# Row normalisation and the first mLSTM pass in one block, tile by tile

## What was changed

The normalisation block is gone; its work stands in the mLSTM block, and each engine's list interleaves it with the first pass. The first six tiles are normalised ahead; after that each unit of the first pass has one tile in front of it, six tiles ahead of the unit's number. The square sum stays on ScalarE (it carries 1/1024 in its scale); VectorE adds epsilon; GpSimd raises to the power of -1/2 and scales the tile; the eight transposes go into one bank and leave it in one VectorE instruction. Weights are issued by GpSimd between tiles, in the order of their use. The tile buffers lie in memory of the second pass. The memory's keys and values are computed after the second group of 512 tokens, the gate weights' product after the first.

```diff
+        @block.gpsimd   # SyncE loads the tiles as before, four ahead
+            for k in range(NTILE):
+                load_weights(k)
+                pool.wait_ge(n_ms, k + 1)
+                pool.tensor_tensor(out=rs(k), in0=rs(k), in1=mhalf[:, 0:1], op=ALU.pow).then_inc(n_rs, 1)
+                pool.wait_ge(n_rs, k + 1)
+                pool.tensor_scalar(out=xnb[k % 3], in0=xtb[k % 4], scalar1=rs(k), scalar2=1.0, op0=ALU.mult,
+                                   op1=ALU.mult).then_inc(n_xn, 1)
...
+            def turn_rows(k):
+                pe.wait_ge(n_xn, k + 1)
+                if k >= 4:
+                    pe.wait_ge(n_ev, k - 3)
+                o = ps[4 + k % 4][:].bitcast(BF16)
+                for c in range(8):
+                    t = pe.transpose(out=o[:, c * 128:(c + 1) * 128], in_=xnb[k % 3][:, c * 128:(c + 1) * 128],
+                                     identity=ident_bf[:])
+                t.then_inc(n_tr, 1)
...
+            pe.wait_ge(n_const, 1)
+            for k in range(6):
+                turn_rows(k)
+            pe.wait_ge(n_wx, 128)
             for b in range(NB):
+                pe.wait_ge(n_ev, 6 + 4 * b)
                 for h in range(4):
+                    if 4 * b + h + 6 < NTILE:
+                        turn_rows(4 * b + h + 6)
                     project(("xm", 4 * b + h), lambda c: wm_bf[:, c, h * 128:(h + 1) * 128],
                             lambda c: hT[:, c, b * 512:(b + 1) * 512])
+                if b == 0:
+                    gate_weights()
+                if b == 1:
+                    memory_kv()
                 if b >= 1:
                     gates(b - 1)
...
+            def square(k):
+                act.wait_ge(n_x[k % 4], 16 * (k // 4 + 1))
+                if k >= 3:
+                    act.wait_ge(n_tr, k - 2)
+                act.activation(out=xnb[k % 3], in_=xtb[k % 4], func=AF.Square, scale=1.0 / 32,
+                               accum_out=ss(k)).then_inc(n_sq, 1)
+            for k in range(7):
+                square(k)
             for b in range(NB):
                 for h in range(4):
                     n = 4 * b + h
+                    if n + 7 < NTILE:
+                        square(n + 7)
                     if n >= 2:
                         silu_conv((n - 2) // 4, (n - 2) % 4)
...
+            def mean_square(k):
+                dve.wait_ge(n_sq, k + 1)
+                if k >= 4:
+                    dve.wait_ge(n_xn, k - 3)
+                dve.tensor_scalar(out=rs(k), in0=ss(k), scalar1=EPS, scalar2=None, op0=ALU.add).then_inc(n_ms, 1)
+
+            def turned(k):
+                dve.wait_ge(n_tr, k + 1)
+                dst, t0, g0 = (memT, k * 128, G_MEM) if k < 2 else (hT, (k - 2) * 128, G_X)
+                dve.tensor_tensor(out=dst[:, :, t0:t0 + 128],
+                                  in0=ps[4 + k % 4][:].bitcast(BF16).rearrange("p (c t) -> p c t", t=128),
+                                  in1=part[:, g0:g0 + 8].unsqueeze(2).to_broadcast([128, 8, 128]), op=ALU.mult).then_inc(n_ev, 1)
...
+            for k in range(6):
+                mean_square(k)
+                turned(k)
             for b in range(NB):
+                if b == 1:
+                    gate_weights()
+                if b == 2:
+                    memory_values()
                 for h in range(4):
                     n = 4 * b + h
+                    if n + 6 < NTILE:
+                        mean_square(n + 6)
+                        turned(n + 6)
                     ca = caccb[n % 2]
                     dve.wait_ge(freed(("xm", n)), nth(("xm", n)))
                     for j in range(3):
```

More of the change, by code:

```diff
@@ L60, in build_nc @@
         mask_bf = sbuf(top, "mask_bf", [128, 128], BF16)
-        ones_bf = sbuf(top, "ones_bf", [128, 128], BF16)
         ident_bf = sbuf(top, "ident_bf", [128, 128], BF16)
@@ L68, in build_nc @@
         wm_bf = wm_cm.__enter__()
-        norm_stage(nc, top, sbuf, sem, ps, cst_d, par_d, wkv_v, win_v, mem_d, x_d, cstt, part,
-                   mask_bf, ones_bf, ident_bf, kmT, vm1, hT, wm_bf)
-        mlstm_stage(nc, sbuf, sem, ps, psw, (wq_d, wk_d, wv_d), wif_d, cstt, part, ident_bf, xmy, hT, wm_bf)
+        mlstm_stage(nc, sbuf, sem, ps, psw, (cst_d, par_d), (wkv_v, win_v, (wq_d, wk_d, wv_d), wif_d), (mem_d, x_d),
+                    cstt, part, (mask_bf, ident_bf), (kmT, vm1), xmy, hT, wm_bf)
         wm_cm.__exit__(None, None, None)
@@ L79, in build_nc, with mlstm_stage @@
     return nc
-def norm_stage(nc, top, sbuf, sem, ps, cst_d, par_d, wkv_v, win_v, mem_d, x_d, cstt, part,
-               mask_bf, ones_bf, ident_bf, kmT, vm1, hT, wm_bf):
+def mlstm_stage(nc, sbuf, sem, ps, psw, consts_d, weights_d, rows_d, cstt, part, small_bf, mem_kv, xmy, hT, wm_bf):
+    cst_d, par_d = consts_d
+    wkv_v, win_v, wqkv_d, wif_d = weights_d
+    mem_d, x_d = rows_d
+    mask_bf, ident_bf = small_bf
+    kmT, vm1 = mem_kv
     NTILE = 2 + NT
-    n_cst, n_wkv, n_wm = sem("n_cst"), sem("n_wkv"), sem("n_wm")
+    n_cst, n_const = sem("n_cst"), sem("n_const")
@@ L86, in norm_stage @@
     n_x = [sem("n_x%d" % i) for i in range(4)]
[L87 to L200, removed]
@@ L203, in mlstm_stage @@
-def mlstm_stage(nc, sbuf, sem, ps, psw, wqkv_d, wif_d, cstt, part, ident_bf, xmy, hT, wm_bf):
+    n_sq, n_ms, n_rs, n_xn, n_tr, n_ev = sem("n_sq"), sem("n_ms"), sem("n_rs"), sem("n_xn"), sem("n_tr"), sem("n_ev")
+    n_wx, n_wkv, n_wo = sem("n_wx"), sem("n_wkv"), sem("n_wo")
     ident, triu, m1c, ones_f = (cstt[:, 128 * i:128 * (i + 1)] for i in range(4))
@@ L210, in mlstm_stage @@
     m_conv, m_xcv = sem("m_conv"), sem("m_xcv")
-    m_wt, m_wtc, m_mg, m_mgc = sem("m_wt"), sem("m_wtc"), sem("m_mg"), sem("m_mgc")
+    m_kv = sem("m_kv")
     m_gate, m_gtok = sem("m_gate"), sem("m_gtok")
@@ L217, in mlstm_stage @@
     l_ln, l_xs, l_y = sem("l_ln"), sem("l_xs"), sem("l_y")
-    order = [("xm", 4 * b + h) for b in range(NB) for h in range(4)]
+    order = []
+    for b in range(NB):
+        order += [("xm", 4 * b + h) for h in range(4)]
+        if b == 0:
+            order += [("wt", 0), ("wt", 1), ("mg", 0)]
+        if b == 1:
+            order += [("km", 0), ("km", 1), ("vm", 0), ("vm", 1)]
     order += [(n, h) for h in range(4) for n in ("q", "kf")]
@@ L263, in mlstm_stage @@
         caccb = [zsb[0][:].rearrange("p h t -> p (h t)").bitcast(F32)[:, 512 * i:512 * (i + 1)] for i in range(2)]
-        ktb = [sbuf(es, "kt%d" % i, [128, 4, 128], BF16) for i in range(2)]
-        V2b = [sbuf(es, "V2_%d" % i, [128, 4, 129], BF16) for i in range(3)]
-        sqkb = [sbuf(es, "sqk%d" % i, [128, 4, 128], BF16) for i in range(2)]
+        scr = sbuf(es, "scr", [128, 4, 512], BF16)
+        ktb = [scr[:, i, :].rearrange("p (h d) -> p h d", d=128) for i in range(2)]
+        sqkb = [scr[:, 2 + i, :].rearrange("p (h d) -> p h d", d=128) for i in range(2)]
+        vc = sbuf(es, "vc", [128, 5 * 516], BF16)
+        vcv = [vc[:, 516 * i:516 * (i + 1)].rearrange("p (h d) -> p h d", d=129) for i in range(5)]
+        V2b, Cnbb = vcv[0:3], [vcv[4], vcv[3]]
         Cn = sbuf(es, "Cn", [128, 4, 129], F32)
-        Cnbb = [sbuf(es, "Cnb%d" % i, [128, 4, 129], BF16) for i in range(2)]
         hsb = [sbuf(es, "hs%d" % i, [128, 4, 128], F32) for i in range(3)]
@@ L271, in mlstm_stage, with wkv, row_tile, ss @@
         mhalf = sbuf(es, "mhalf", [128, 4], F32)
+        ssb = sbuf(es, "ssb", [128, 8], F32)
+        xtb = [t[:].rearrange("p h t -> p (h t)").bitcast(F32) for t in (kTb[1], zsb[1], scr)] + [vc[:, 0:2048].bitcast(F32)]
+        xnb = [t[:].rearrange("p h d -> p (h d)").bitcast(BF16) for t in hsb]
+        memT = xmy[:, 0, CX + 2048:CX + 4096].rearrange("p (c t) -> p c t", t=256)
+        def wkv(c, f0, f1):
+            return xcv[:, c // 2, 2048 + (c % 2) * 1024 + f0:2048 + (c % 2) * 1024 + f1]
+        def row_tile(k):
+            return mem_d[k * 128:(k + 1) * 128, :] if k < 2 else x_d[(k - 2) * 128:(k - 1) * 128, :]
+        def ss(k):
+            return ssb[:, 2 * (k % 4):2 * (k % 4) + 1]
+        def rs(k):
+            return ssb[:, 2 * (k % 4) + 1:2 * (k % 4) + 2]
         AB = [ps[4], ps[5]]
@@ L302, in nmr_of, with _ @@
             return smb[c % 2][:, 60:64]
+        @block.sync
+        def _(sp):
+            sp.dma_start(out=cstt[:], in_=cst_d[:, :]).then_inc(n_cst, 16)
+            sp.dma_start(out=part[:], in_=par_d[:, :]).then_inc(n_cst, 16)
+            for k in range(NTILE):
+                if k >= 4:
+                    sp.wait_ge(n_xn, k - 3)
+                sp.dma_start(out=xtb[k % 4], in_=row_tile(k)).then_inc(n_x[k % 4], 16)
         @block.gpsimd
         def _(pool):
-            for j in range(3):
-                pool.dma_start(out=wqkv[:, j, :, :], in_=wqkv_d[j].rearrange("h d e -> d h e")).then_inc(m_w, 16)
@@ L308, in _, with load_weights @@
-            pool.dma_start(out=wif_bf[:], in_=wif_d.rearrange("(j p) g -> p j g", p=128)).then_inc(m_w, 16)
+            pool.memset(mhalf[:], -0.5)
```

(113 more changed lines are left out.)

## What the kernel has to compute

```python
h = rmsnorm(x, norm_g)                        # x: (4096, 1024) per core
proj = h @ w_in                               # 1024 x 4608
x_m, o_m, z_m, q_d, k_d, v_d, z_d, q_c, z_c = split(proj)
x_cv = silu(causal_depthwise_conv(x_m, conv_w, conv_b))      # 4 taps, 512 channels
q, k, v = x_cv @ wq, x_cv @ wk, x_m @ wv      # per head, 4 heads of 128
gates = concat(q, k, v) @ w_if + b_if         # 8 gate values a token
h_t = mlstm_chunkwise(q, k, v, gates)         # 32 chunks of 128 tokens
y_m = (head_layernorm(sigmoid(o_m) * h_t) + skip * x_cv) * silu(z_m)
y_d = rmsnorm(diff_causal_attention(q_d, k_d, v_d)) * silu(z_d)
kv = rmsnorm(mem, mem_norm_g) @ w_mem_kv      # mem: (256, 1024)
y_c = softmax(q_c @ km) @ vm * silu(z_c)
out = rmsnorm(x + concat(y_m, y_d, y_c) @ w_out, final_g)
```

## Where the time went without the edit

| what | value |
| --- | --- |
| time, median of 3 runs | 1784.77 us (1784.08 to 1790.1) |
| the profiled execution: time, span of its slowest core | 1787.73 us, 1786.2 us |
| spans of the eight cores | 1772.5 to 1786.2 us |
| busy: TensorE, ScalarE, VectorE, GpSimd | 1401.7, 985.8, 855.2, 193.6 us |
| first VectorE copy of the gate columns (after the whole first pass) begins at | 219.66 us |
| granted TensorE clock, from 0 to 125 us in stretches of 25 us (TensorE busy 3.04 to 15.23 us of each) | 1.00 |
| the same from 125 to 150 us, 150 to 200 us, 200 to 225 us, 225 to 250 us | 0.80, 1.00, 0.80, 0.73 |
| bytes moved by DMA in the first four stretches of 25 us | 202, 235, 212, 215 GB/s |

### Profiler output for the unedited kernel

One profiled execution on the slowest core, in us unless ns is written; L12 is line 12 of the kernel. 1 busy time (PEld: TensorE's weight loads), 2 busy tenths in 40 slices (PEclk: granted clock), 3 DMA queues, 4 the chain that ended last, 5 costly groups with the idle time before them and its releaser, 6 DMA issues. The chain is left out here.

```text
span 1786.2 us, 34623 instructions; the slowest of 8 cores (1772.5 to 1786.2 us)
## 1 busy us (share of the span) xinstructions
PE 1401.7 (78%) x11364; PEld 788.1 (44%) x11364; DVE 855.2 (48%) x2353; ACT 985.8 (55%) x1592; POOL 193.6 (11%) x259
## 2 busy tenths in 40 slices
PE   1348766655655599998999999998996799919998
PEld 1233333333333355555555555555554344404443
DVE  2447845555557354325433353335423477714554
ACT  4856644444444166775777677776686466612222
POOL 1000013333334300010001000000001000010000
PEclk9999888899998799999999999999998899959999
DMA  9740000000000500020001100000000211064664
GB/s 216 218 104 1 1 1 1 1 1 1 1 1 1 48 1 2 2 25 1 2 2 14 12 2 1 2 2 1 2 2 6 21 13 13 1 138 136 208 201 154
DMA packets 46844, 69.66 MB, mean 39 GB/s; under 512 B 30160, under 2 KB 30288, under 8 KB 46672
## 3 DMA queue, kind: packets, MB, share of 16 engines
q1 hardware_dynamic: 14544, 52.34, 9.4%
q0 software_dynamic: 32128, 15.10, 7.6%
HBM read 65.75 MB, written 16.78 MB: 46 GB/s over the span
## 5 line engine op out<-in xcount | busy, mean ns | idle before, releaser
L966 ACT ACTIVATE pt<-psw 128x1024 bf16<-128x1024 f32 (+1 forms) x576 | 510.5, 964 | 179.9 <-PE psw L904 176.2
L921 PE MATMUL psw<-V,pt 128*128 128x129 bf16 x4224 | 344.7, 223 | 12.6 <-DVE osb L1019 6.2
L921 PEld LDWEIGHTS psw<-V,pt 128*128 128x128 bf16 x4224 | 243.1, 98 | 137.5 <-issue 132.3
L904 PE MATMUL psw<-qd,kd 64*128 64x512 bf16 (+3 forms) x1152 | 215.2, 368 | 5.8 <-ACT pt L966 2.4
L882 PE MATMUL psw<-hT,wd 128*128 128x512 bf16 x768 | 183.1, 383 | 15.0 <-POOL V L857 11.5
L367 PE MATMUL psw<-hT,wm_bf 128*128 128x512 bf16 x512 | 138.2, 420 | 52.8 <-DVE hs L743 42.9
L1137 PE MATMUL psw<-hT,wc 128*128 128x512 bf16 x512 | 123.8, 387 | 12.5 <-DMA wc<-w_in 11.8
L860 POOL TENSOR_TENSOR dsm<-dsm,dmhalf 128x4 f32<-128x4 f32 x32 | 32.2, 1008 | 735.5 <-DVE dsm L1046 735.5
L882 PEld LDWEIGHTS psw<-hT,wd 128*128 128x128 bf16 x768 | 71.3, 98 | 88.4 <-issue 20.1
L367 PEld LDWEIGHTS psw<-hT,wm_bf 128*128 128x128 bf16 x512 | 50.3, 105 | 122.2 <-issue 83.2
L904 PEld LDWEIGHTS psw<-qd,kd 64*128 64x128 bf16 x1152 | 59.5, 93 | 97.5 <-issue 50.3
(11 more groups left out here) (192 smaller groups left out, 2140.9 us busy)
## 6 DMA issues: line engine op xcount, KB each, us to landing
xt<-x SPq DMA_DIRECT2D x32, 512.0 KB, 4.6
hT<-x SPq DMA_DIRECT2D x32, 512.0 KB, 5.4
out<-hT SPq DMA_DIRECT2D x32, 512.0 KB, 3.7
wd<-w_in POOLq DMA_DIRECT2D x16, 256.0 KB, 10.2
wm_bf<-w_in POOLq DMA_DIRECT2D x8, 384.0 KB, 39.4
hT<-w_out POOLq DMA_DIRECT2D x12, 256.0 KB, 20.6
wkv_bf<-w_kv POOLq DMA_DIRECT2D x8, 256.0 KB, 16.9
wc<-w_in POOLq DMA_DIRECT2D x8, 256.0 KB, 8.3
```

Source lines behind the costliest of these rows:

```text
L904: x = pe.matmul(pair(s)[:, m, f:512], lhsT=kdb[h % 2][r, kb * 128:(kb + 1) * 128], rhs=qdb[(8 * h + g) % NQ][r, f:512], start=True, stop=T ...
L921: x = pe.matmul(ps[4 + a // 3][:, (a % 3) * 129:(a % 3 + 1) * 129], lhsT=ptb[s % NP][:, m, t * 128:(t + 1) * 128], rhs=V1b[h % 2][:, kb, : ...
L966: act.activation(out=ptb[s % NP][:, :, f:512], in_=pair(s)[:, :, f:512], func=AF.Exp).then_inc(d_exp, 1)
```

## On the chip

Slower: a run takes 7.0% more time than it did.

The changed kernel takes 1911.12 us (median of four runs), the kernel before 1784.42 us on the same chip: the ratio is 1.0696, 95% interval 1.0675 to 1.0717, slower by 127 us. One of the four runs took 2044.32 us, with cores 4 to 7 at a lower granted clock, and the ratio is taken without it.

What follows compares the result with a forecast made beforehand. A closed loop through four engines was taken to bound the fused block: 46 us start, 285 us for 28 units, 10 and 8 us put the gate columns near 349 us, 129 us later; 1915 us, range 1880 to 1985 us.

Steps and rivals of the forecast that it cites:

- the steps of a unit: Fused block, one unit: epsilon 0.15, power 1.01, scaling 1.6, transposes 1.01, projection 1.89, copies 1.24, taps 2.39, handovers 0.9 us.
- the rival: Fused block: engines overlap and VectorE sets the pace, about 1735 us; faster by over 0.5% was given 0.06.
- The mechanism of the prediction: Fused block: the order of VectorE's list makes each unit a closed loop, nothing overlaps, 10.2 us a unit.
- the start: First six tiles, one by one: about 5.7 us each after some 12 us until the first lands, 46 us.
- the 28 units with the two weight products: Fused block: 28 units carrying a tile, 285 us, plus gate weights and memory products, 8 us.
- the last four units: End of the fused block, ahead of the gate columns: four units taking 10 us.
- Nothing was to change behind the gate columns: Rest of the kernel from the first gate columns on: no change in time claimed.
- the power: GpSimd's step in each unit's loop, raising to the power: 1.01 us.
- scaling 1024 values: Scaling step in each unit's loop: 1.6 us, put from 1.26 us for 512 values with two full inputs.
- The transposes: TensorE's eight transposes of a tile in each unit's loop: 1.01 us.
- The projection: TensorE's projection in each unit's loop, behind the transposes: 1.89 us.
- the half clock: TensorE in the loop: lower clock lengthens transposes and projection by up to 2.9 us a unit; minority chance.

## Afterwards

### Why the prediction was right

**The main cause.** The fused block lost because the order of VectorE's list made each of its units one chain through four engines. For a tile VectorE added epsilon and at once waited for that tile's transposes, with GpSimd's power and scaling in between; the unit's projection stood behind those transposes on TensorE, the taps waited for the projection, and the next tile's epsilon stood behind the taps. A unit took 10.18 us, the sum of its steps, while no engine was busy for half of the time. With the epsilon alone moved one tile ahead, and nothing else, the kernel took 1756.95 us instead of 1911.12 us, and was 1.7% faster than before the change. Even then the chain was not gone: a turn of it took 10.29 us and carried two units, 5.0 us each.

**The direction and the size.** The prediction added up the steps of a unit, 10.2 us, and set this against the rival that the engines overlap and VectorE's throughput sets the pace (about 1735 us). It put the gate columns at 349 us and the kernel at 1915 us. Measured: 10.18 us, 349.64 us, 1911.12 us. The rival was wrong for this order; with the epsilon ahead the time came within 22 us of it, but not by its mechanism, because two units a turn of the chain set the pace there. The mechanism of the prediction was right. That its time was right within 4 us was in part luck, because wrong terms cancelled: the start was put at 46 us and took 38.6, the 28 units with the two weight products were put at 293 us and took 299, the last four units were put at 10 us and took 12. Nothing was to change behind the gate columns; that part became 5.2 us shorter, and no run shows why.

**The terms that were wrong and cancelled.**

- GpSimd was put at 1.01 us for the power, from an instruction on 128x4, and 1.6 us for scaling 1024 values. It took 0.56 and 1.12 us: 0.9 us too much in the sum, some 32 us over 34 tiles. The scaling estimate came from 512 values with two full inputs (1.26 us); with one full input, twice the values take less. The Trainium skill, page "GPSIMD Engine Reference", section 3.1 "Elementwise — side-by-side cycle accounting", says that two inputs take turns at the read port (about 2.6 cycles an element) and a short loop body needs 1.03. By these, 512 elements with two inputs at 1.2 GHz would be 1.11 us and 1024 with one 0.88 us, estimates; the trace agrees in the order, with 1.26 and 1.12 us.
- The transposes were put at 1.01 us, but the projection starts 0.81 us after them: 0.2 us too much, some 7 us over 34 tiles.
- The projection was put at 1.89 us, its length in the first pass before, where TensorE had been idle for 0.5 us ahead of it. It took 3.15 to 3.62 us. The prediction gave the half clock a minority chance, because the granted clock had read 1.00 at a similar TensorE load in the normalisation block. That step failed: TensorE waited 6.2 us in each unit and its mean granted clock was 0.66 from 75 to 325 us. The price named for the half clock, up to 2.9 us a unit, doubled the transposes too, whose 1.01 us was already their length at the lower level (0.61 us at the full clock). With TensorE's waits filled by twenty-six matmuls a unit without use, the projection was back at 1.89 us and the kernel took 1870.33 us. So a forecast right by 4 us had left out at least 41 us, and the two terms above, some 39 us too much together, hid it.

**What was not the cause.** GpSimd was not short of time: it was idle for 8.3 us of a unit until VectorE's epsilon came. But two more of its instructions a tile, 1.06 us together, cost 36.1 us over 34 tiles, as a link of a chain must. With the projection moved ahead of the transposes on TensorE the chain lost two steps, a unit took 6.6 to 7.1 us, and the kernel 1816.77 us. The half clock was not the main cause either: with it gone the kernel was still 81 us slower than before the change.

### What to carry to other kernels

When two phases are merged into in-order lists, follow one item through all lists and ask whether its last step stands ahead of the next item's first step on the same engine; if so, the period is the sum of the steps, whatever the busy shares say. List the first step of the next item ahead of the wait for this one: here that was one short instruction moved by one tile, worth 154 us. Then ask again: one tile ahead did not open this loop but let each turn carry two units, so the period to expect was half of the sum. In such a loop work out the sum a second time with TensorE's steps at their length at the lower clock; here the projection alone grew from 1.89 to over 3.15 us.

### What the runs showed of the hardware that was not expected

- The granted clock of the first stretches is not to be trusted by itself. In the changed kernel it reads 1.00 up to 60 us (the number before the last two of the second row below), while a projection in that time took 3.62 us, 0.43 us a matmul, and eight transposes 1.01 us. At a granted 1.00 between 100 and 300 us, in the kernel whose TensorE was kept busy with twenty-six more matmuls a unit, the same took 1.89 and 0.61 us. The transposes of the kernel before took 1.01 us too, at a granted 1.00. Here durations showed the level where the granted clock did not, and spoke against the prediction's reason for a minority chance. The Trainium skill, page "TensorE: Matmul & The Clock Gate", section "Part 1: The HAM clock gate (the "warmup" mystery)", under "Wait — 56ns, not 53.3ns?", gives 426.7 ns from start to start for 512 columns at the lower level and 215.7 ns at the upper. The traces agree, with 0.43 us a matmul here and 0.216 us with TensorE kept busy, where twenty-six took 5.78 us and fourteen 3.19 us.

```profile
41.84 3.62 PE L312 MATMUL psw<-hT,wm_bf 128*128 128x512 bf16 x8
...
40.00:60.00 20.00, 8.85 (x32) 3.76 (x32) 6.97 (x10) 5.12 (x9) 4.65 (x7) 1.00 0.76 113
```

- In this kernel a fill that ended too early was of little use: after 3.19 us of matmuls at 1.00 and 2.9 us of idle time the clock was at 0.54 for the work that counted, and only 14 us were won; with twenty-six matmuls, which filled the wait, it was 41 us.
- GpSimd's power on one column took 0.56 us, on four columns 1.01 us.
